# Storing layer 0's input tiles after the last modulation slabs, and splitting a weight tile ahead of a fill

**Profile.** How to read it: one execution, slowest core, us unless ns; L and a number is a source line. 1 busy time by engine, 2 the same in 40 slices (tenths; PEclk the granted TensorE clock), 3 DMA queues, 4 the chain that set the end, 5 groups by cost and what they waited for, 6 DMA issues and landing times.

```text
span 2953.6 us, 52648 instructions
## 1 busy us (share of the span) xinstructions
PE 2834.2 (96%) x22294; PEld 2634.3 (89%) x22294; DVE 1093.6 (37%) x1568; ACT 878.7 (30%) x1265; POOL 238.5 (8%) x381
## 2 busy tenths in 40 slices
PE   4789999999999989999999999999999999999998
PEld 3679998888999989899998989989899898899998
DVE  4334542323334353233342423334234342533422
ACT  3255553323332232232222222223232132311321
POOL 1020000000001000010100101010010101110111
PEclk8899999999999999999999999999999999999999
DMA  9974535666654433352533525344252533664442
GB/s 322 316 229 122 155 87 160 202 188 204 206 164 134 138 95 112 126 158 76 179 101 121 162 79 176 101 136 148 79 183 79 169 115 114 192 214 130 129 129 67
DMA packets 525812, 442.84 MB, mean 150 GB/s; under 512 B 12255, under 2 KB 492021, under 8 KB 525056
## 3 DMA queue, kind: packets, MB, share of 16 engines
q1 hardware_dynamic: 485664, 300.30, 35.4%
q0 software_dynamic: 39808, 139.43, 13.4%
q10 hardware_dynamic: 144, 0.07, 0.0%
HBM read 370.36 MB, written 72.51 MB: 150 GB/s over the span
## 4 chain that ended last, share of the span: by engine, by line
PE 92%; DMA 4%; ACT 1%; DVE 1%; issue 1%; POOL 0%; ACTq 0%; SPq 0%; DVEq 0%; POOLq 0%
PE PJ L1608 74%; DMA W_raw<-in_ada_w_even 3%; PE X L2094 2%; PE X L1590 2%; PE AD L1627 2%; PE X L2088 2%; PE X L2061 1%; PE X L2031 1%; PE X L2022 1%; PE PJ L1973 1%; PE X L1620 1%; PE X L1627 1%; DMA work<-in_x_prompt 0%; PE AD L1635 0%; PE X L1744 0%
## 5 line engine op out<-in xcount | busy, mean ns | idle before, releaser
L1608 PE MATMUL PJ<-act_hi,W_hi 128*128 128x272 f32 x5760 | 1680.4, 292 | 4.4 <-DVE W_lo L1066 3.9
L1608 PE MATMUL PJ<-act_hi,W_lo 128*128 128x272 f32 x5760 | 1661.1, 288 | 0.0
L1608 PE MATMUL PJ<-act_lo,W_hi 128*128 128x272 f32 x5760 | 1660.8, 288 | 0.0
L1608 PEld LDWEIGHTS PJ<-act_hi,W_hi 128*128 128x128 f32 x5760 | 1087.2, 189 | 42.4 <-issue 33.2
L1608 PEld LDWEIGHTS PJ<-act_lo,W_hi 128*128 128x128 f32 x5760 | 1087.1, 189 | 3.3
L1608 PEld LDWEIGHTS PJ<-act_hi,W_lo 128*128 128x128 f32 x5760 | 1084.9, 188 | 0.0
L1066 DVE TENSOR_TENSOR W_lo<-W_raw,W_hi 128x2048 fp32r<-128x2048 f32 x185 | 423.8, 2291 | 628.2 <-ACT W_hi L628 627.1
L628 ACT ACTIVATE W_hi<-W_raw 128x2048 fp32r<-128x2048 f32 x185 | 353.0, 1908 | 280.7 <-PE PJ L1608 249.1
L632 ACT ACTIVATE tiles<-PJ 128x272 f32<-128x272 f32 (+1 forms) x222 | 88.1, 397 | 1036.4 <-PE PJ L1608 1031.8
L1506 DVE SCALAR_TENSOR_TENSOR W_raw<-W_raw,work,X 128x512 f32<-128x512 f32 x128 | 90.0, 744 | 148.4 <-PE X L2031 148.4
L1627 PE MATMUL AD<-W_raw,cs 128*32 128x256 f32 x1280 | 85.6, 412 | 29.7 <-DMA W_raw<-in_ada_w_even 25.3
(11 more groups left out here) (365 smaller groups left out, 2235.3 us busy)
## 6 DMA issues: line engine op xcount, KB each, us to landing
W_raw<-in_w_in_odd SPq DMA_DIRECT2D x96, 1024.0 KB, 5.9
W_raw<-in_ada_w_even SPq DMA_DIRECT2D x24, 2048.0 KB, 9.9
W_raw<-in_ada_w_odd SPq DMA_DIRECT2D x24, 2048.0 KB, 8.4
W_raw<-in_w_in_even SPq DMA_DIRECT2D x40, 1024.0 KB, 11.3
W_raw<-in_state_ret POOLq DMA_DIRECT2D x64, 512.0 KB, 6.7
out<-W_raw POOLq DMA_DIRECT2D x64, 512.0 KB, 3.2
W_raw<-in_w_out_odd SPq DMA_DIRECT2D x32, 1024.0 KB, 5.9
W_raw<-in_w_out_even SPq DMA_DIRECT2D x16, 1024.0 KB, 5.8
```

The lines of the kernel that those rows point to most:

```text
L1608: last = mm(PJ[:, c, 0:HALF], w[:, par, k], x[:, k, c * HALF:(c + 1) * HALF], start=(k == 0 and a == 0), stop=(k == KT - 1 and a == 2))
```

**Starting point.**

| | before |
|---|---|
| median time | 2951.18 us |
| span of the profiled execution | 2953.6 us |
| TensorE matmul busy | 2834.2 us (96%) |
| VectorE busy | 1093.6 us (37%) |
| ScalarE busy | 878.7 us (30%) |
| chain that ended last: TensorE / DMA | 92% / 4% |
| modulation slabs of layer 0 on the chain | 3% |
| mean granted TensorE clock | 0.981 |

**Computes.**

```
def ada_norm(x, c, ada_w, ada_b, norm_g):
    mod = jax.nn.silu(c) @ ada_w + ada_b                  # "modulation"; ada_w is 2048 x 6144
    shift, scale, gate = jnp.split(mod, 3, axis=-1)
    h = rms_norm(x, norm_g) * (1 + scale[:, None]) + shift[:, None]
    return h, gate[:, None]

def even_layer(x, c, ...):                                # layer 0
    h, gate = ada_norm(x, c, ada_w, ada_b, norm_g)
    qa, ka, va, ga, qb, kb, vb, gb, lr = split_cols(h @ w_in, EVEN_SPLITS)
    ...                                                   # windowed attention and gated linear attention
    return x + gate * (mixed @ w_out), ...

def odd_layer(x, c, ...):                                 # layer 1: retention
    h, gate = ada_norm(...)
    ...
    return x + gate * (o @ w_out), ...
```

**Modification.** GpSimd's wait ahead of the two stores changes from "14 of the modulation units have been added" to "all eight transfers into each of the two slab buffers have landed". On VectorE, the fill of `LR` and the low split of weight tile 2 move ahead of the wait for the first half of that store and of the fill of `biasS` that needs it.

```diff
-            pool.wait_ge(s["ad_ev"], 14)
+            for sl in range(2):
+                pool.wait_ge(adl[sl], 16 * 8)
             pool.wait_ge(s["xa"], 10)
             pool.wait_ge(s["xd"], 10)
             for a, done in ((8, "res_st"), (0, "res_st2")):
...
             link(V.memset(relb[32:33], 1.0))
+            V.memset(LR[0:32], 1.0).then_inc(s["kn_ready"], 1)
+            split_lo(2, 0)
             dve.wait_ge(s["res_st"], 16)
             V.memset(biasS, NEG).then_inc(s["bs_ld"], 1)
-            V.memset(LR[0:32], 1.0).then_inc(s["kn_ready"], 1)
-            split_lo(2, 0)
             link(TS(qg8, vecT2[:, 22:23], 0.125, None, ALU.mult))
```

**Estimate beforehand.** At about 126 to 166 us the DMA queues were taken as the limit, with TensorE waiting; 3 to 4 us of added store traffic, less relief from the tail and later loads and copies, left 2 us net: 2953 us, range 2946 to 2958.

**After the run.** The edit hardly moved the run time (+0.22%).

The changed kernel takes 2957.6 us (median of 9 runs, 2952.68 to 2959.71) against 2951.21 us for the kernel before, measured again beside it (9 runs, 2945.48 to 2954.12): ratio 1.0022, 95% interval 1.0012 to 1.0032. It is slower, by about 6 us.

What follows compares the result with a forecast made beforehand.

Steps and rivals of the forecast that it cites:

- the side of 0.2% that was given a chance of 0.11: Whole kernel: slower than before by over 0.2%, chance 0.11; within 0.2% was given 0.79, faster 0.1.
- the last slab gets the queues to itself, but this buys nothing directly: Eighth pair's last slab, issued at 125.92: no direct gain, since the products ahead set TensorE's start at 135.40.
- 1 to 1.3 MB more is still to move, 3 to 4 us: When slab 16 and the weight tile queue up: stores leaving 6 us later have this much left, at about 348 GB/s.
- the slack that the prediction saw in the transfer's tail: Slab 16's tail, 156 to 160 us: DMA engines only 0.61 busy at 197 GB/s, so not pure bandwidth.
- The step that failed: Beside slab 16: small loads and cache copies waiting for the store's first half start later, standing less in its way.
- 2 us net: Around slab 16: cost taken as left of the 3 to 4 us after the tail's slack and later loads and copies.
- The other side: At slab 16: if mainly the cache copies hold it up, it could land some 5 us sooner, at 2946 us.
- the reorder on VectorE only keeps the later store from delaying the first split: VectorE's fill and split: no wait to remove, as the fill waited only 0.20 us before.

**Why the prediction was right in its direction and too small in its size.**

**What the change costs, and through what.** Holding the two stores of the input tiles (2.2 MB each) until the last modulation slab has landed costs about 6 us in 2951 (2957.6 us, ratio 1.0022, interval 1.0012 to 1.0032). The forecast was 2953 us, range 2946 to 2958: the measured time is near the upper end of the range, and on the side of 0.2% that was given a chance of 0.11. With that wait changed alone the kernel took 2956.37 us (1.0020, 1.0011 to 1.0029), and with the new order on VectorE alone it didn't move (0.9999, 0.9990 to 1.0008). TensorE waits for slab 16, 2 MB of the gate's modulation weights, and more of the stores now goes through the DMA engines while that slab is under way: its transfer grew from 22.45 to 26.71 us. Over the runs, that transfer follows the bytes that the engines move in it (mean GB/s of that stretch in the trace, times its length):

| stores issued ahead of slab 16's issue | slab 16, issue to landing | moved meanwhile |
|---|---|---|
| 11.14 us (before), 11.25 us (VectorE's order alone) | 22.45, 22.55 us | 7.4, 7.5 MB (330, 331 GB/s) |
| 4.55 us (the change) | 26.71 us | 8.5 MB (319 GB/s) |
| 2.4 us (the wait alone) | 28.83 us | 9.3 MB (322 GB/s) |
| after slab 16 has landed | 10.0 us | 3.3 MB (333 GB/s) |
| 36.3 us (two modulation units earlier) | 9.6 us | 3.2 MB (334 GB/s) |

The rate hardly differs; the bytes do. Slab 16 and the weight tile ahead of it are 3.1 MB of them.

The loads go out on SyncE's queue and the stores on GpSimd's. The Trainium skill, in "DMA: Bandwidth & Descriptors", section "Queues, rings and completion order", says that each DMA engine goes round its queues in turn, packet by packet. The table doesn't test that, as the stores in it were issued ahead of the load or after it had landed; what agrees is the run with the stores two units earlier, where a slab issued at 106.98 us, 1.5 us ahead of the stores, took 22.99 us: a store on another queue takes its share of the time of a load already issued.

**That the last slab gets the queues to itself, but this buys nothing directly: right.** The last slab of the eighth pair landed 8.1 us after its issue instead of 11.1, but TensorE reads that pair right behind the products ahead of it in both traces, with no DMA in the chain between them. What the wait protects was not on the path there. In another execution, of the kernel before with its cache copies moved, the stores did slow the last slab (13.69 us, and TensorE waited for it), so the aim isn't empty; but when the stores were issued two units earlier still, slowing a slab to 22.99 us, the kernel took the same time as before (1.0001, 0.9991 to 1.0011). There the stores' bytes cost no more beside the slabs than they had cost beside slab 16.

**That 1 to 1.3 MB more is still to move, 3 to 4 us: right, and a little low.** Slab 16's transfer grew by 4.26 us, and 1.1 MB more was moved in it (8.5 for 7.4), which at 330 GB/s is 3.4 us; the rest goes with the lower mean rate, 319 GB/s. So the slack that the prediction saw in the transfer's tail took up nothing. The bytes were put off in a hole: 2.8 us of DMA time unused between the last slab's last bytes and the stores' first, when the engines were 0.49 and 0.82 busy in two stretches of 4 us, about 1 MB at 348 GB/s; before, they were full there. By this sum the new place is worse than the earlier ones because it doesn't only move the bytes but leaves a hole in front of them; no run filled the hole with the stores left in that place, so this much is argued.

**The step that failed: that small loads and cache copies which wait for the store would start later too and stand less in slab 16's way, so that 2 us net were left of 3 to 4.** There was no such relief. The first of these loads is issued 5.7 us after slab 16's issue and the first copy 8.8 us after it in both kernels, because GpSimd is released there by the last normalized tile (VectorE's `act_lo`) and not by the store, whose first half landed 8.4 us after its issue and so before that. The estimate took the wait that is named last in the program for the one that ends last. With the later wait alone the store did end last, and the loads and copies came 1.1 us later; slab 16 still took 28.83 us.

On top came 1.1 us that the sum didn't have. In both kernels TensorE started again at half its clock (granted 0.50, the 1.2 GHz level). In the kernel before, the full clock came back in the stretch from 164 to 168 us (0.83); in the changed kernel that stretch was still at 0.50, and the first half product took 7.34 us instead of 6.24. The longer stop (14.7 for 10.5 us) doesn't account for it: with the later wait alone the stop was 16.9 us and that product took 6.50. How much of the 1.1 us belongs to the change stays open. 4.26 + 1.1 makes the 5.35 us of the two traces, against 6.4 us by the medians.

**The other side, that slab 16 is held up mainly by those copies and lands 5 us sooner with them behind it: its condition did not occur, but the copies do count.** The change didn't move them against slab 16. With them issued some 30 us later, the changed kernel took 2954.03 us (1.0010, 1.0001 to 1.0019) with slab 16 in 20.51 us, and the kernel before 2949.89 us (0.9992, 0.9983 to 1.0001) with slab 16 in 13.49 us. They lengthen the wait in both kernels, and the difference between the two stays without them: 0.18% by these ratios.

**That the reorder on VectorE only keeps the later store from delaying the first split: it wasn't even needed for that.** With the later wait and the old order, the fill waited 1.16 us for the store and was done at 139.9 us, while the split couldn't begin until 153.3, behind ScalarE's high part of the same tile.

**What stays open.** Each trace is one execution, and the slab loads ahead of the stores put the read of the eighth pair anywhere from 129.1 to 135.5 us, in kernels that are alike up to there. The traced execution of the changed kernel was 3.5 us ahead at that point. With the later wait alone the traced execution was 6.4 us ahead there (129.08 for 135.47) and read slab 17 at almost the same time as the kernel before (194.43 and 194.23). Whether an execution that arrives early loses some of its lead in the shared engines, change or no change, can't be told from one trace each, so the 5.35 us of the traces may hold some of that; the medians, which hold all such cases, carry the verdict.

**What to carry to other kernels.**

In this stage, where DMA is the limit, the stores' bytes couldn't be scheduled away: wherever they went, something came to wait behind them. Ask which wait they end up in front of, and whether the new place leaves the engines unused for a moment. A wait that clears the road for one transfer is worth something only if that transfer is what ends an engine's wait; here the next one in line was. And before counting on later issues behind a wait, look which of the waits in front of them ends last.

**What the runs showed that was not expected.**

- Two copies of 496 KB from DRAM to DRAM weighed heavily beside a load: moving them cut slab 16's transfer from 26.71 to 20.51 us with the change (the stores left 3.4 us ahead of slab 16's issue there, not 4.55), and from 22.45 to 13.49 without it (where the stores also left 4.6 us earlier against slab 16's issue, 15.7 us ahead instead of 11.1).
- Four places for the same two stores, over some 40 us of issue times, gave only two times: 2951 to 2952 us for the two early ones, about 2957 us for the two late ones. The latest freed slab 16 altogether (10.0 us), and the store's own users took back as much.
